# Hybrid attention and convolution block on 8 cores: the relative bias added by VectorE in PSUM instead of by TensorE products

## The edit

The bias products leave TensorE's steps. The table is now laid out by key once, by two f32 products (`flip`) that VectorE scales into an f32 tile of 128 x 4 x 256. In the 76 near steps the score products start their banks themselves; VectorE adds the table to both banks of the pair in place, in one instruction, and the exponential waits for that addition besides the scores. The score items are no longer gathered into runs, and the orders of all five engines, the banks of the projection units and the slots of two buffers are laid anew.

```diff
+NEAR = {i: (128, 256) if j == 4 * t - 1 else (0, 128) if j == 4 * t + 3 else (0, 256) for i, (h, t, j) in enumerate(STEPS) if j >= 4 * t - 1}
...
-        def scores(steps):
-            for i in steps:
-                if near(i) is not None:
-                    h = STEPS[i][0]
-                    lo, hi = near(i)
-                    wait_emptied(("scores", i))
-                    q.wait_ge("bt8", 1)
-                    for bank in plan.bank["scores", i]:
-                        e.matmul(ps[bank][:, 0:hi - lo], anti[:, :], BT8[:, h, lo:hi], start=True, stop=False, skip_group_check=True)
...
+        def scores(i):
...
-                                   start=near(i) is None, stop=True, skip_group_check=True)
+                               start=True, stop=True)
...
+        def flip(i):
+            wait_emptied(("flip", i))
+            q.wait_ge("bt_in", 16)
+            q.wait_ge("eyes", 1)
+            e.matmul(ps[2][:, :], antif[:, :], btf[:, 2 * i:2 * i + 2, :].rearrange("p h n -> p (h n)"), start=True, stop=True).then_inc(signals["flip"], 1)
...
                 q.wait_ge("scores", i + 1)
+                if i in NEAR:
+                    q.wait_ge("bias", no["bias", i])
...
-                for h in range(4):
-                    ins = e.tensor_scalar(out=BT8[:, h, :], in0=btf[:, h, :], scalar1=8.0, scalar2=None, op0=ALU.mult)
-                ins.then_inc(signals["bt8"], 1)
+                i, = a
+                q.wait_ge("flip", i + 1)
+                e.tensor_scalar(out=bias8[:, 2 * i:2 * i + 2, :].rearrange("p h n -> p (h n)"), in0=ps[2][:, :], scalar1=8.0, scalar2=None,
+                                op0=ALU.mult).then_inc(signals["bt8"], 1)
+            elif kind == "bias":
+                i, = a
+                h = STEPS[i][0]
+                lo, hi = NEAR[i]
+                q.wait_ge("bt8", 2)
+                q.wait_ge("scores", i + 1)
+                s = pdd[plan.bank["scores", i][0] // 2][:, :].rearrange("p (c n) -> p c n", c=2)[:, :, 0:hi - lo]
+                e.tensor_tensor(out=s, in0=s, in1=bias8[:, h, lo:hi].unsqueeze(1).to_broadcast([128, 2, hi - lo]), op=ALU.add).then_inc(signals["bias"], 1)
...
-                    q.wait_ge("unit", no["unit", "a", n - 2, 3])
+                    q.wait_ge("unit", max(no["unit", what, n - 2, 3] for what in ("a", "b")))
```

More of the change, by code:

```diff
@@ L1 @@
-import itertools
 import math
@@ L82 @@
     "pe": (
[L83 to L86, removed]
@@ L87 @@
-        "mmoommmmmoo"),
+        "iiiiiiiiiiiiiiiiiiiiivvvvqkgiiiiiiiiiiiiiiiiiiiqvivvvigkabakbqvvvbaRkvqvvvvbbbabaaaababbaFbaabFbaabbbaasCsspgsppsqspsCspspkppsspksspCpssksps"
+        "ppppssCsspgspppspspspsptsspkspsppMssqpsppspqsstsppspsVspspppspqsCptsspgppsspsqppssCsspkpspspptpssgppssCspskppsskppssCppgspssptpsskspspMpsspp"
+        "ppqssgsppspptssspVsppqspsqspCspppstsgspsppqsspCsspkpsptpsgsppsppsCspskspskppssCspppgspsptsskspspMppssqspsppgpsppssptVspssppqpsqspspsCsptsgpp"
+        "ssppscsppsspCpspscssptsppspgssppsCcppsspcsppsCspsgsppspptspscpssppMcspssgsppspptpscVcpcpccctccctcmmmmmmmmmomommoommmmmomommoommmmmmmoommmoom"
@@ L88 @@
+        "mmmmoommmmmoo"    ),
     "act": (
-        "vvkgvvkgbbkvvbklvvbbbbbbbbbbbbbeeeSgeeeeeeSkeekeeSeekeeeoooeeSgeeoooeeeeeekeeMeeeoooeeeeeeeLReoooeeeyeegeeyyeeySeeSkeeegeeeoooeeSkeekeoooeeS"
-        "geeeekeeMeeeoooegeeeeeeLoooeeReeyeeygeeyySeeeeSkeegeeeoooeeSkeekeoooeeSgeeeekeeMeeeoooegeeeeeeLoooeeReeyeegeyeyeceeeySSeeceeeegoooeeeScoooee"
-        "ceeeeSgeeeeceooMoeeceegeeeLRcyoooyccyccycccccGGGGGGGGGGGGGGGGGGGGQQNNGGGGQQNNGGGGGGGGGGGGQQNNGGGGQQNNGGGGGGGGGGGGGGQQNGGNGGGGQQNGGNGGGGGGGGQ"
@@ L92 @@
-        "QNGGNGGGGGGGGQZQZ"),
+        "vvkgvvkgbbkvbvlkvbbbvbbbbbbbbbbeeegeSeeeSeekeekeeSeekeeoeeooSeegeoooeeeeeekeeMeeeeoooeeeeeeeLoRoeoeySegeeeeyyeeeekeeyegeSeeoooeekeekoooSeeSg"
+        "eeeeekeeMeoeeoogeeeeeeeLoooeReeeyyeegeeyeeySSekeeegeoooeeSeekeekoeooeeSgeeeekeeMeeeooogeeeeeeeLoooeeeReeeyygeyeeecSeeySeeceeeooegoeeecoooeec"
+        "SeeeegeeSeeceoMoeoceegeeeeLRocyooyccyccccyccGcGGGGGGGGGGGGGGGGGGQGQGGNGNGQQGNNGGGGGGGGGGGQQNGNGGQGGQNNGGGGGGGGGGGGQGQNGGGNGGGQGQGNGGNGGGGGGQ"
+        "QNGGGGNGGGGGGQZQZ"    ),
@@ L93 @@
     "dve": (
[L94 to L97, removed]
+        "0vvqgvvqgu1uq2vv68uq374vvuuuuuuu55uuuuuuygqybbybbbbbbybrlodgsmrolfFdTbsmbbfFbbCqCCMqbrlCbTbbobdVsmqfFyrTlAodUgsmfqAAFybUUbbTbbAgbbUybbrlodsm"
@@ L98 @@
+        "yrflFogdTbbsmbbbCfFqCCCrgbblMTbobbdVsmqfrlqodFsymTAAUgfFqAUybAbUTbbUbgbbybrlbodsmfyrlFodgTbsbmbbfFbMCqCCCrlobgdbTbbbVsmfqFrolqdyTAsgmUAAUfbc"
+        "bFUybbAUbcbbTbbgrlodysmcfrolcFdysbmbgbTbbfcFCMCrcblobdbgbsbTmCVfFCcAUrAlcocUdAccUsmcTfFTcAUcwccwWwWWwWWWwwwWWwWwwRWRiijjhwWhGGDDRwWiRjihjGwh"
+        "DwWGDwWWwWwWRiwjWRijhhWGDwwGRijhRWijGhGWwDDWwWDwwWWwWwwRijRWhijhwWwWRwWRiijhwjhWwWWwWwWRiwRjhijHwWhWwHwWwWwWRnzijzRijnzzEE"    ),
     "pool": (
-        "xxxxxxxxxxxxxxxxxxxx1xxxxYYYYoxQpoQpoQpSSSoYSQpYYoQpYoQpxoQpoSQSSYpSYYoQpYoQpoQpoSSSQSYpcYcoYQpcocQxYxpcocQpSSScoxcQcSpcccxxxxxxxxxxxmxxxxcc"
@@ L100 @@
-        "mccmmmmmmmmrrmmrrmmmmmmrrmmrrmmmmmmmrrGmDmmGDrrGmDmmGmDmrrmDmDmmmrZrZ"),
+        "xxxxxxxxxxxxxxxxx1xxxxxxxYYYoQYxpoQpoQpSSSoYQpSYYoQpoYQpxoQpoSQSSYSpoQYpoYQYpoQpoSSQSpSccYoQYpcYoQcxYpcocQpSSScxxocQSpcxccxxcxcxxxxmxxmxxmcx"
+        "xcmxmmmmcrmmrmrmrmmmmmrmrmrrmmmmmmrmmrGGDmmmDrrGmmDGmmDrrmDmmDmmmrZrZ"    ),
     "sp": (
-        "12uuuuuuuuuuuuuuuunxxxxxssxxssxxssxxssxxssxxssxssssss"),
+        "1uu2uuuuuuuuuuuuuuxxxnxxxssxsxxsxxssxsssxxsxxssssssss"    ),
 }
-UNIT_BANKS = "45674567456745674567456745674567456745674567333333333333333333333333333333333333333333334536734567"
@@ L106 @@
-TH_SLOTS = "0123012301230123012300123123010231230012132301230123130231023120"
-GATE_SLOTS = "0123203120312031"
+UNIT_BANKS = "65374543453437574673453767574365456337374757333333333333333333333333333333335333335333334536734567"
+TH_SLOTS = "2233232331330103321331012322132212000322132132013113032021032013"
+GATE_SLOTS = "2031312303120320"
 def acc_place(c, rr):
@@ L137, in pieces @@
           "q": unit("q", q), "k": unit("k", k), "g": unit("ga", ga), "v": unit("v", range(NTB)), "b": unit("b", mt), "a": unit("a", mt),
-          "c": unit("gc", gates["pe"]), "C": each("conv", tc), "M": each("mean", range(4)), "V": each("var", range(4)), "R": [("rows",)],
+          "c": unit("gc", gates["pe"]), "C": each("conv", tc), "M": each("mean", range(4)), "V": each("var", range(4)), "R": [("rows",)], "F": [("flip", 0), ("flip", 1)],
           "s": each("scores", range(len(STEPS))), "p": each("pv", range(len(STEPS))), "t": each("tr", TILES), "m": each("mg", merge_units()),
@@ L145, in pieces @@
            "Q": each("sqr", range(NTB)), "N": each("nrm", blocks), "Z": [("scaled", a, 0), ("scaled", a, 1)]}
-    dve = {"0": [("setup",)], "1": [("eyes2",)], "2": [("lhsg",)], "3": [("gfar",)], "4": [("grow",)], "5": [("bt8",)], "6": [("lamq",)],
+    dve = {"0": [("setup",)], "1": [("eyes2",)], "2": [("lhsg",)], "3": [("gfar",)], "4": [("grow",)], "5": [("bt8", 0), ("bt8", 1)], "b": each("bias", NEAR), "6": [("lamq",)],
            "7": [("neglam",)], "8": [("late",)], "v": each("v_dve", V_DVE), "q": each("q", q), "g": each("sga", ga), "u": each("u", mt),
@@ L194, in emptier @@
             return [("sig", *a, 0), ("sig", *a, 1), ("m1", *a), ("m2", *a)]
-        return {"conv": lambda: [("y", *a)], "mean": lambda: [("mean_sb", *a)], "var": lambda: [("var_sb", *a)], "rows": lambda: [("grow",)],
+        return {"conv": lambda: [("y", *a)], "mean": lambda: [("mean_sb", *a)], "var": lambda: [("var_sb", *a)], "rows": lambda: [("grow",)], "flip": lambda: [("bt8", *a)],
                 "scores": lambda: [("exp", *a)] * 2, "tr": lambda: [("oaT", *a)], "out": lambda: [("resid", *a)] * 2}[kind]()
@@ L213, in banks @@
                 banks = [FB]
-            elif kind == "rows":
+            elif kind in ("rows", "flip"):
                 banks = [2]
@@ L424, in build @@
     pT = [A.alloc("pT", [128, 2, 512], BF16) for _ in range(4)]
-    BT8 = A.alloc("BT8", [128, 4, 256], BF16)
-    anti = A.alloc("anti", [128, 128], BF16)
+    bias8 = A.alloc("bias8", [128, 4, 256], F32)
     epi_off = A.p
@@ L576, in var @@
             chain(ps[FB][:, :], lambda c: onesdiv[:, :], lambda c: ysq[:, c, :], 4).then_inc(signals["var"], 1)
-        def near(i):
+        def scores(i):
             h, t, j = STEPS[i]
-            return (128, 256) if j == 4 * t - 1 else (0, 128) if j == 4 * t + 3 else (0, 256) if j >= 4 * t else None
-        def scores(steps):
-            for i in steps:
-                if near(i) is not None:
-                    h = STEPS[i][0]
-                    lo, hi = near(i)
-                    wait_emptied(("scores", i))
-                    q.wait_ge("bt8", 1)
-                    for bank in plan.bank["scores", i]:
-                        e.matmul(ps[bank][:, 0:hi - lo], anti[:, :], BT8[:, h, lo:hi], start=True, stop=False, skip_group_check=True)
[L593 to L602, removed]
```

(31 more changed lines are left out.)

## The program it belongs to

```python
def diff_attention(q, k, v, lam, rel_bias):      # 4 heads, HEAD_DIM = 64, S = 2048
    ...
    def block(args):
        ...
        s = jnp.einsum('bqhcd,bkhcd->bhcqk', q_i, k).astype(jnp.float32) * scale  # c = 0, 1
        bias = rel_bias.astype(jnp.float32)[t5_causal_bucket(q_pos, k_pos)]      # (Q,S,H)
        bias = bias.transpose(2, 0, 1)[None, :, None]
        mask = k_pos[None, :] <= q_pos[:, None]
        s = jnp.where(mask, s + bias, -1e30)
        p = jax.nn.softmax(s, axis=-1)
        p = p[:, :, 0] - lam * p[:, :, 1]
        return jnp.einsum('bhqk,bkhe->bqhe', p.astype(v.dtype), v)
...
    o = diff_attention(q, k, v, lam, rel_bias)
    o = rms_norm(o, subln_w[l]) * (1.0 - lambda_init)
    o = o.reshape(B, S, ATTN_WIDTH) * jax.nn.silu(g_attn)
    y_attn = o @ w_attn_proj[l]
    # a convolution branch of the same width, a merge of both by gates, an output product, a LayerNorm
```

## Where the time went without the edit

| | before |
|---|---|
| device time, median of 3 | 650.56 us (649.62 to 651.17) |
| profiled execution: its own time | 649.61 us |
| profiled execution: span of the slowest core | 648.1 us (cores 644.7 to 648.1) |
| busy: TensorE products (PE) | 593.0 us, 92% |
| busy: VectorE (DVE) | 298.9 us, 46% |
| busy: ScalarE (ACT) | 305.3 us, 47% |
| busy: GpSimd (POOL) | 214.7 us, 33% |
| chain of work that ended last: PE | 70% of the span |
| same, bias products (L592) | 2% of the span |

### One profiled run, no edit

The page is one execution under the profiler, slowest core; times in us unless marked ns, Lnnn a source line. Parts: engine busy times, 40 slices in busy tenths (PEclk is TensorE's granted clock), DMA queues, the critical chain, the costliest instruction groups (busy, mean ns, idle before and its releaser), DMA issues.

```text
span 648.1 us, 12391 instructions; the slowest of 8 cores (644.7 to 648.1 us)
## 1 busy us (share of the span) xinstructions
PE 593.0 (92%) x4223; PEld 310.2 (48%) x4282; DVE 298.9 (46%) x524; ACT 305.3 (47%) x462; POOL 214.7 (33%) x214
## 2 busy tenths in 40 slices
PE   3896999999999999899988986899999999999993
PEld 1342444454555555455544542344444444467771
DVE  1123321213666356635563676722266336634366
ACT  0221111367788778777886655322244233324442
POOL 8000000003162325222443437762222222227852
PEclk9998999999999999999999998899999999999997
DMA  8994272012301112121011434299123023112322
GB/s 110 169 154 73 62 135 36 12 51 53 77 16 40 49 37 55 43 52 43 1 40 31 73 61 97 43 165 212 36 97 131 32 66 122 74 29 82 145 90 83
DMA packets 28322, 48.27 MB, mean 74 GB/s; under 512 B 6079, under 2 KB 19812, under 8 KB 27876
## 3 DMA queue, kind: packets, MB, share of 16 engines
q0 software_dynamic: 9152, 19.93, 19.9%
q1 hardware_dynamic: 19108, 27.54, 13.8%
HBM read 50.13 MB, written 8.39 MB: 90 GB/s over the span
## 4 chain that ended last, share of the span: by engine, by line
PE 70%; DMA 8%; DVE 6%; issue 5%; POOL 4%; ACT 3%; SPq 2%; DVEq 0%; ACTq 0%; POOLq 0%
PE pd L509 43%; PE pd L673 8%; PE pd L622 8%; PE pd L564 5%; PE pd L602 5%; DMA xT<-xt 4%; DMA bcp<-b_conv_proj 2%; PE pd L592 2%; SPq L1233 1%; DMA wg<-w_gate 1%; DMA u<-upad 1%; POOL xT L1089 1%; DVE od L988 1%; ACT pT L742 1%; DVE th L825 1%
## 5 line engine op out<-in xcount | busy, mean ns | idle before, releaser
L742 ACT ACTIVATE pT<-pd 128x1024 bf16<-128x1024 f32 (+3 forms) x160 | 138.0, 901 | 37.7 <-PE pd L602 33.5
L509 PE MATMUL pd<-xT,wg 128*128 128x512 bf16 (+1 forms) x629 | 116.6, 336 | 1.5 <-DMA wg<-w_gate 0.9
L622 PE MATMUL pd<-vaug,pT 128*128 128x130 bf16 x1088 | 85.6, 221 | 2.6 <-ACT osb L751 1.7
L509 PEld LDWEIGHTS pd<-xT,wg 128*128 128x128 bf16 x640 | 62.5, 98 | 50.2 <-issue 1.4
L622 PEld LDWEIGHTS pd<-vaug,pT 128*128 128x128 bf16 x1088 | 65.2, 98 | 40.8 <-issue 31.3
L509 PE MATMUL pd<-xT,wh 128*128 128x512 bf16 x311 | 73.9, 379 | 8.3 <-DVE sga L825 3.2
L791 ACT ACTIVATE sg<-pd 128x512 f32<-128x512 f32 (+1 forms) x80 | 39.0, 508 | 87.2 <-PE pd L509 76.5
L1181 POOL TENSOR_TENSOR mergedT<-sg,sg 128x512 bf16<-128x512 f32 (+1 forms) x40 | 45.8, 1148 | 87.1 <-DVE sg L1013 87.1
L715 ACT ACTIVATE th<-pd 128x512 f32<-128x512 f32 x48 | 28.4, 599 | 75.9 <-PE pd L509 56.0
L509 PE MATMUL pd<-xT,wab 128*128 128x512 bf16 x251 | 58.1, 392 | 5.1 <-DVE vaug L891 4.7
L673 PE MATMUL pd<-wout,mergedT 128*128 128x512 bf16 x249 | 55.7, 379 | 0.5 <-POOL mergedT L1181 0.2
(11 more groups left out here) (121 smaller groups left out, 739.0 us busy)
## 6 DMA issues: line engine op xcount, KB each, us to landing
xres<-x SPq DMA_DIRECT2D x16, 512.0 KB, 3.5
y<-hres SPq DMA_DIRECT2D x14, 512.0 KB, 2.6
u<-upad SPq DMA_DIRECT2D x192, 33.8 KB, 1.9
wg<-w_gate POOLq DMA_DIRECT2D x8, 512.0 KB, 14.3
wh<-w_head POOLq DMA_DIRECT2D x3, 768.0 KB, 9.0
u<-upad SPq DMA_DIRECT2D x64, 33.7 KB, 1.9
xT<-xt POOLq DMA_DIRECT2D x8, 256.0 KB, 16.1
wab<-w_ab POOLq DMA_DIRECT2D x4, 512.0 KB, 16.7
```

Source lines behind the costliest of these rows:

```text
L509: ins = e.matmul(out, left(c), right(c), start=(c == 0), stop=(c == n - 1))
L622: ins = e.matmul(ps[own][:, col:col + 130], pT[i % 4][:, c, (rr - r) * 128:(rr - r + 1) * 128], vaug[:, j, h, :], start=(j == 0 and first) ...
L742: e.activation(out=pT[i % 4][:, :, 0:ncol], in_=src[:, :, 0:ncol], func=AF.Exp, scale=SCALE).then_inc(signals["exp"], 1)
```

## A guess before measuring

The prediction took TensorE to bound the attention stage: 13.6 us of bias products saved, less 2 us of layout products and 4 us of stops, about 7.5 us net, so 643 us, with 635 to 654 us as the range.

## On the chip

Change in run time: +2.9%.

The change made the kernel slower: 669.26 us (median of 4, 668.36 to 670.37) against 650.48 us before, a ratio of 1.029 with a 95% interval of 1.028 to 1.030, so 18.8 us more. The profiled execution has a span of 666.7 us on its slowest core, core 6.

A forecast was written before the change was run, and what follows sets the result against it.

The forecast's parts named there:

- TensorE sets the pace in the attention: Attention stage: TensorE bounds it, busy 246.6 of 264 us at full granted clock, against ScalarE 199 and VectorE 137 us.
- 13.6 us off TensorE: Attention near steps: removing bias products, 48 at 0.22 us and 28 at 0.11 us, takes 13.6 us off TensorE.
- Two layout products, 2 us together: Table layout: the two new f32 products were estimated to cost 2 us together.
- 43 us more on VectorE: Attention near steps: 76 additions, 48 at 0.69 us and 28 at 0.35 us, raise VectorE from 137 to 180 us.
- Every tenth of them stops TensorE, 4 us: Attention: if a tenth of the additions' 43 us becomes stops of TensorE, 4 us go back.
- The way to the other side, 655 us: Near steps: scores, addition, exponential in series; 0.25 us more stop per addition beside the 4 us, 19 us back, about 655 us.

## Looking back

### Why the prediction was wrong

The prediction was 643 us, in a range of 635 to 654 us, and faster at 0.69; 669.3 us were measured, 18.8 us above the kernel before. The step that failed is a term that it left out: it summed what the moved work costs (13.6 us of bias products saved, 2 us of layout products, 4 us of stops behind the additions) and took the orders of the five engines, which the change lays anew, as neutral. These orders are the main cause of the slowdown, in two places.

- **In the attention they cost 11.1 us.** With neither bias products nor additions in the kernel, the attention takes 259.7 us in the orders of before and 270.8 us in the new ones. The whole account of the attention is 8.2 us saved by leaving out the bias products, 11.1 us for the orders and 4.2 us for the additions: 7.1 us more.
- **Ahead of the attention the place of one transfer costs 8.2 us.** The new order of the DMA queue issues the round trip of the bias rows through HBM behind the shifted copies for the convolution. TensorE, which now needs the table for the layout products, stands 4.9 us for it on the slowest core, and runs at a lower granted clock behind the stop (0.91 in a window of 20 us). With this transfer alone put back to its place of before, the attention starts at 124.9 us instead of 133.1 us, and the change took 660.7 us. It is the new place together with the layout products that costs this: with the new orders, but with bias products and no layout products, the attention starts at 125.1 us. The other 3.0 us by which it started later than before (121.9 us) were not taken apart; the layout products alone take 2.0 us of TensorE.

Moving, besides, a 4.4 us set-up of VectorE behind the item that TensorE waits for gave 653.3 us, 16.0 us less than the change and about 3.5 us more than the kernel before. That is not the change freed of what it had made worse: TensorE stands at this set-up in the kernel before too (4.7 us, against 5.6 us after), and the kernel before with the set-up moved was not tried.

Point by point:

- **"TensorE sets the pace in the attention": right.** It was busy 254 of 268 us at full clock, and taking the bias products out of the old order shortened the stage.
- **"13.6 us off TensorE": right as work, too large as time.** Left out of the old order, the products were worth 8.2 us (attention 267.9 to 259.7); between the two kernels without additions in the new order, 8.6 us (279.4 to 270.8). In the old order TensorE's busy time fell by 12.7 us, but its idle time grew by 4.4 us, mostly in waits for VectorE: the prediction took the waits around the products as unchanged. Before the bias products were left out, 8.4 us had been expected for another reason: a score product uses 64 rows of the array at a time and its neighbours 128, the turn from one kind to the other costs time, and a bias product ahead of the scores was thought to hide it. That this came so near 8.2 us was luck. The turn is real: from the first of eight products with v to the next group's first product it is 0.454 us in the trace of before if a bias product follows (33 cases), and 0.549 to 0.561 us if a score product does (12 cases). But behind a bias product it is paid as well, between the bias product and the first score product. The Trainium skill, "TensorEngine Tiling (Array Packing)", "Key Properties", says that changing the tiling mode drains TensorE; the trace fits that, with about 0.1 us in each direction.
- **"Two layout products, 2 us together": the size was right, the wait behind them was missed.** They take 1.02 us each at the full clock (with the transfer put back and the set-up moved). Being TensorE's own instructions, they made TensorE wait for the table; the kernel before left that wait to VectorE.
- **"43 us more on VectorE": right.** The 76 additions are busy 44.5 us, 0.70 us a wide one and 0.43 us a narrow one.
- **"Every tenth of them stops TensorE, 4 us": right in the new orders alone.** There the additions cost 4.2 us (attention 270.8 without them, 275.0 with them); 2.0 us of this are idle time of TensorE, and 1.7 us one more fall of its granted clock. In the old orders they cost 21.3 us (259.7 to 281.0). So the exchange of products for additions lengthens the attention by 13.1 us in the old orders (267.9 to 281.0) and shortens it by 4.4 us in the new ones (279.4 to 275.0), which is less than the new orders cost. The prediction put together the cheap additions of one order and the short attention of the other.
- **The way to the other side, 655 us: not what happened, and added up wrongly.** Its 19 us on top of the 643 us make 662 us, outside the range that was given. Near steps in series are there in the old orders (the exponentials wait 31.8 us for additions), but they are not what made the kernel after slow: without its additions it still takes 664.7 us.

What the 11.1 us consist of can be read in the windows over the attention, of the kernel before without its products (first line) and of the change without its additions (core 4 and core 1; TensorE's busy us is the first number behind the length):

```profile
122.80:382.50 259.70, 241.76 (x2386) 128.80 (x2386) 139.09 (x231) 200.34 (x284) 88.77 (x83) 1.00 0.20 46
```

```profile
136.01:405.20 269.19, 244.13 (x2385) 129.82 (x2385) 139.20 (x231) 200.44 (x284) 87.52 (x82) 1.00 0.17 40
135.40:406.20 270.80, 245.83 (x2385) 130.18 (x2385) 139.21 (x231) 200.68 (x284) 87.49 (x82) 0.99 0.17 40
```

Idle time grows from 17.9 to 25.0 us, so by 7 us. Busy time at the full clock grows by about 2.4 us (core 4). The rest, 1.7 us, is a fall of the granted clock, which six of the eight cores show once in the attention (0.66 in the 5 us from 275 us on core 1) and cores 4 and 6 do not. A part of the busy time is the turn: the new order spreads the scores over 123 runs instead of 101 (87 single steps, where before had 42). At 0.2 us for each, 22 runs would be 4.4 us, an estimate from the chain that is more than the busy time shows. Which places of the new order cause the 7 us of idle time was not tried. That an order exists which has the additions' short wait and the old order's few turns was not tried either.

### What to carry to other kernels

When a change comes with orders laid anew, the order is a term of the sum: look in the diff for every item that moved in front of another on the same engine or queue, also in stages that the change is not about, and ask what the displaced item feeds. An instruction taken off the bounding engine saves its duration only if the waits around it do not grow: here 12.7 us of busy time went and 4.4 us came back as idle time. A stop found after a change is a cost of the change only if the same place had none before, so look there too. A run whose time comes out as expected does not yet show the reason: read the trace for the mechanism. A cost that one engine hands to another should be measured with either order, since an order fitted to one kind of work can be bad for the other.

### What the runs showed of the hardware

- A run of 64-row score products between products of 128 rows costs TensorE about 0.1 us on the way in (0.549 against 0.454 us from eight products with v to the next group) and about 0.1 us on the way out (eight products with v 0.56 us behind scores, 0.45 us otherwise). A product of 128 rows put in front does not take this away: from a pair of bias products, 0.109 us apart, to the first score product it is 0.314 us.
- After a stop of 5.6 us TensorE fell from 2.4 to 1.2 GHz for a part of the next microseconds (granted clock 0.83 over 60 to 80 us); without the stop the same window had 1.00. The two stops are 10.5 us on the slowest core; without them the stretch was 14.7 us shorter (median of the cores).
- In the attention, each fall of the granted clock (0.66 over 5 us) made the stage 1.6 us longer: 273.4, 275.0 and 276.5 us on the cores with one, two and three of them, with TensorE busy 246.4, 248.0 and 249.5 us and idle 27.0 us on all that have a complete record.
- VectorE's addition in place on two PSUM banks, with an f32 operand from SBUF repeated over both, took 0.70 us for 512 columns and 0.43 us for 256.
